# A decoder step's three inner LayerNorms: the mean squared on ScalarE, tiles centered one by one, the next chunk taken by input tiles

## Chip, cores and metric

One Trainium2 chip, one core. The metric is the device time of one execution in microseconds (us); the time of a kernel is the median over several executions.

## The reference

One inference step of a decoder with two layers, for 256 prompt tokens and 8 sample tokens at once (264 columns), width 2048, all in float32. Layer 0 mixes tokens with stick-breaking attention and retention heads, layer 1 with a Mamba-2 mixer; each is followed by a gated feed-forward block with a short convolution. Around each of the four sub-layers stands a residual with a LayerNorm:

```python
def _layer_norm(x, g, b):
    xf = x.astype(jnp.float32)
    mu = jnp.mean(xf, axis=-1, keepdims=True)
    var = jnp.mean(jnp.square(xf - mu), axis=-1, keepdims=True)
    return ((xf - mu) * lax.rsqrt(var + LN_EPS) * g.astype(jnp.float32) + b.astype(jnp.float32)).astype(x.dtype)
...
        x = _layer_norm(DN_ALPHA * x + m, ln1_g[layer], ln1_b[layer])
        f, fc = _conv_ffn(x, fconv0[layer], w_up[layer], conv_w_ffn[layer], conv_b_ffn[layer], w_down[layer])
        ffn_c.append(fc)
        x = _layer_norm(DN_ALPHA * x + f, ln2_g[layer], ln2_b[layer])
```

The matrix products in front of a norm (`m`, `f`) and behind it (`_conv_ffn`, the next mixer) carry nearly all the arithmetic.

## The kernel before

The state `x` lies with features on partitions: 16 tiles of 128 x 264. Every float32 product is made of three matmuls on split operands: `hi` is the weight rounded to the matmul's format and `lo` the remainder, `xh` and `xl` are the same for the input, and TensorE adds `hi*xh`, `hi*xl` and `lo*xh` (L665 to L667, all 128x264) in one of four PSUM banks `acc`.

Weights come in chunks of 1 MB: 4 input tiles (index `k`) by 4 output tiles (index `n`), so 16 groups of three matmuls, 48 in all. SP loads a chunk into `raw`, ScalarE copies it into `hi` (L564), VectorE subtracts to make `lo` in place (L574). A panel of four output tiles takes as many chunks as the input has groups of four tiles. The phases run in a fixed order: `ab`, `out_ab`, `up0`, `down0`, `bc`, `dt`, `ssd`, `out_ssd`, `up1`, `down1`, and the four norms stand behind `out_ab` (l=0), `down0` (l=1), `out_ssd` (l=2) and `down1` (l=3). The first three are the inner norms; behind them the first panel of `up0`, `bc` and `up1` needs all 16 normed tiles, four to a chunk. Each engine has its own program, which Python writes out in order; engines wait for one another with counting semaphores (`wait_ge`, `then_inc`). Nothing is reordered by a scheduler.

`products` (L642) is TensorE's part of a phase. Its inner `body` runs over the chunks of one pass (`j`), the output tiles `n` and the input tiles `k`. With `split` set to a positive number (`up0`, `bc`, `up1`), the first chunk waits for the input tile by tile at n = 0: `x_first` is counted by the low part of tiles 0 to 2, `x_lo` by the last low part of each group of four; the later chunks of the panel wait for `x_lo` of their group (L654 and what follows). All passes are in one loop.

A norm takes this way. The column sums of `x` and of its squares (around a provisional mean that was taken off earlier) are made on TensorE with a matrix of ones: L2382 adds tile n to `aux[1]`, L2388 the tile's squares, which ScalarE made at L1206, to `aux[2]`. The last L2382 counts `ln_total`, the last L2388 `ln_qsum`. Behind them TensorE runs 24 matmuls whose result nobody uses (L2409, written as 12 in float32 and counted as two each). VectorE's `norm` starts at L1804:

- L1804 the remaining mean `lsum` from `aux[1]`; L1806 its square `ldel2`; L1809 the variance `lvar`.
- ScalarE takes the square root of it (L1208), then makes `hi` of a chunk that is wanted soon.
- L1817 centers the first group of four tiles (128x1056); L1838 is the reciprocal of the root.
- Per tile: L1825 scales (`x * gamma * lvar`), ScalarE makes `xh` with the bias added (L1224), VectorE makes `xl` (L1830, the "low part"). The scaling runs one tile ahead of the low part.
- The other groups are centered as a whole and go the same way; in front of the fourth stands L574 for a chunk that is wanted soon.

In the last norm (l=3) there is nothing behind: whole groups are centered (L1817) and scaled (L1822), ScalarE finishes them (L1213), GpSimd stores them.

Of the kernel before, what the change touches and what calls it, by code (L numbers as in the profile page):

```python
# [10 lines left out]
ALU = mybir.AluOpType  # L11
ACT = mybir.ActivationFunctionType
# [35 lines left out]
CK = 4  # L48
# [258 lines left out]
def param_layout():  # L307
# [21 lines left out]
    "ln_delta", "ln_fin", "ln_mean", "ln_norm", "ln_qsum", "ln_sq", "ln_sqrt", "ln_sum", "ln_total", "ln_var",  # L329
# [17 lines left out]
def build(nc, d):  # L347
# [8 lines left out]
    with ctx:  # L356
# [285 lines left out]
        def products(pe, ph, split=None, side=None, front=None, inner=None):  # L642

            def body(i, last=False, front=None):
                for j in range(ph.body):
# [5 lines left out]
                    for n in range(CN):  # L652
                        if kc == 0:
                            pe.wait_ge(drained, i.at(4 * ph.panels, 4 * (ph.panel0 + pb) + n + 1))  # L654
                        for k in range(CK):
                            a = (j % 4 if ph.ring else kc) * CK + k
                            w = slice((k * CN + n) * P, (k * CN + n + 1) * P)
                            out = acc[n][:, 0:T][:, ::-1]
                            if j == 0 and n == 0 and split:
                                if k < CK - 1:  # L660
                                    pe.wait_ge(R["x_first"], (CK - 1) * (split - 1) + k + 1)
                                else:
                                    pe.wait_ge(R["x_lo"], XB * split + 1)
                            xh_k, xl_k = xh[:, a, :][:, ::-1], xl[:, a, :][:, ::-1]
                            pe.matmul(out, hi[:, s, w], xh_k, start=kc == 0 and k == 0, stop=False)  # L665
                            pe.matmul(out, hi[:, s, w], xl_k, start=False, stop=False)  # L666
                            m = pe.matmul(out, lo[:, r, w], xh_k, start=False,  # L667
                                          stop=kc == ph.kc - 1 and k == CK - 1)
                            if last and inner is not None:
                                inner(j, n, k)  # L670
                        if n < 3 and kc == ph.kc - 1:
                            m.then_inc(acc_done, 1)
                        elif n == 3:
                            m.then_inc(used, 1)
# [6 lines left out]
            if front is not None:  # L681
# [238 lines left out]
        def _(act):  # L920
# [275 lines left out]
            def norm(l):  # L1196
# [3 lines left out]
                for n in range(CN):  # L1200
# [5 lines left out]
                    a(lone[l][:, n, :], x[:, FIRST + n, :], ACT.Square).then_inc(R["ln_sq"], 1)  # L1206
                act.wait_ge(R["ln_var"], l + 1)
# [230 lines left out]
        def _(dve):  # L1438
# [361 lines left out]
            def norm(l):  # L1800
# [3 lines left out]
                ts(lsum[:, :], total, -1.0 / D, None, ALU.mult).then_inc(R["ln_delta"], 1)  # L1804
# [904 lines left out]
```

## Time and profile before

| | |
|---|---|
| Time before | 3035.68 us, median of 3 runs (3035.02 to 3036.43) |
| The profiled execution's own time | 3039.1 us |
| Its span | 3037.4 us |
| Granted TensorE clock, mean over the span | 0.996 |
| TensorE busy (PE) | 2991.6 us, 98% |
| VectorE busy (DVE) | 1977.3 us, 65% |
| ScalarE busy (ACT) | 1622.6 us, 53% |
| GpSimd busy (POOL) | 175.6 us, 6% |
| Memory traffic | 202 GB/s over the span |

Times in the views count from the start of the span. In a timeline a row is the start, the duration, the engine, the line, the operation, its tiles (out<-in) and shapes and a count; brackets give idle time just before and what ended it, when there was some. Rows of one kind that follow one another are merged, with the count at the end. Instructions of one engine overlap a little: the next starts before the one in front has ended, so distances are read from start to start. Matmuls overlap most: 0.28 us long, one begins every 0.12 us, and their ends are modelled. The chain that ended last follows the end of the kernel back to what released each step, and gives the shares of the span by engine and by line.

### The profile page before, as it was taken

The page shows a single profiled execution, that of the slowest core. Times are in us where ns is not written, and L with a number is a line of the kernel's source. Part 1 is how long each engine was busy: PE and PEld are TensorE (multiplying, and loading weights), DVE is VectorE, ACT ScalarE, POOL GpSimd, SP SyncE. Part 2 cuts the span into 40 slices and gives each one's busy share as a digit, 9 for nine tenths or more (in the row PEclk, how much of TensorE's full clock was granted, in tenths as well). Part 3 has the DMA queues.
Part 4 walks back from the last instruction along what each step waited for, and adds up shares of the span by engine and source line. Part 5 has one row for each costly group of instructions (what it writes and reads, how often), then busy time and mean ns, then how long its engine had stood idle before and what let it go on. Part 6 is the DMA issues. An engine that isn't in the chain of part 4 may idle for free.

```text
span 3037.4 us, 60261 instructions
## 1 busy us (share of the span) xinstructions
PE 2991.6 (98%) x25064; PEld 2925.2 (96%) x25064; DVE 1977.3 (65%) x2508; ACT 1622.6 (53%) x1735; POOL 175.6 (6%) x317
## 2 busy tenths in 40 slices
PE   9999999999999999999999999999999999999997
PEld 9999899999999999999999998999999999999997
DVE  5455454677665666767767887877786566566665
ACT  4435575545444444545556767775554444445553
POOL 1010101000000000000002222210000000000000
PEclk9999999999999999999999999999999999999998
DMA  7565667544444545554467787875444544455452
GB/s 280 182 239 207 223 217 284 196 153 174 167 179 183 191 166 214 184 180 166 165 225 254 273 294 263 299 263 196 178 161 183 194 166 180 191 196 178 181 192 84
DMA packets 100667, 614.99 MB, mean 202 GB/s; under 512 B 12912, under 2 KB 13184, under 8 KB 39456
## 3 DMA queue, kind: packets, MB, share of 16 engines
q1 hardware_dynamic: 68688, 498.17, 44.2%
q0 software_dynamic: 31824, 114.61, 11.4%
q8 instruction: 115, 1.88, 0.2%
q14 instruction: 40, 0.33, 0.0%
HBM read 575.44 MB, written 37.28 MB: 202 GB/s over the span
## 4 chain that ended last, share of the span: by engine, by line
PE 87%; DVE 7%; DMA 3%; ACT 2%; issue 2%; POOL 0%; DVEq 0%; POOLq 0%; SPq 0%; ACTq 0%
PE acc L665 28%; PE acc L667 27%; PE acc L666 27%; DVE lo L574 2%; DMA extra<-xds 2%; PE aux L2131 1%; DVE x L1817 1%; DVE xl L1830 1%; ACT hi L564 1%; DVE x L1825 1%; ACT xh L1224 0%; DVE pj L1966 0%; PE aux L2216 0%; DVE x L1984 0%; PE aux L2480 0%
## 5 line engine op out<-in xcount | busy, mean ns | idle before, releaser
L665 PE MATMUL acc<-xh,hi 128*128 128x264 f32 x7552 | 2179.6, 289 | 9.1 <-DVE lo L574 3.8
L667 PE MATMUL acc<-xh,lo 128*128 128x264 f32 x7552 | 2146.5, 284 | 0.0
L666 PE MATMUL acc<-xl,hi 128*128 128x264 f32 x7552 | 2143.0, 284 | 0.0
L665 PEld LDWEIGHTS acc<-xh,hi 128*128 128x128 f32 x7552 | 1425.2, 189 | 31.1 <-issue 19.6
L666 PEld LDWEIGHTS acc<-xl,hi 128*128 128x128 f32 x7552 | 1421.8, 188 | 1.8
L667 PEld LDWEIGHTS acc<-xh,lo 128*128 128x128 f32 x7552 | 1422.0, 188 | 0.0
L574 DVE TENSOR_TENSOR lo<-raw,hi 128x2048 fp32r<-128x2048 f32 x473 | 1077.7, 2287 | 373.6 <-ACT hi L564 372.9
L564 ACT ACTIVATE hi<-raw 128x2048 fp32r<-128x2048 f32 x473 | 897.0, 1905 | 485.0 <-DMA raw<-in_w 320.2
L563 ACT ACTIVATE xh<-pj 128x1056 fp32r<-128x1056 f32 x144 | 156.0, 1083 | 335.2 <-PE acc L667 277.1
L571 DVE TENSOR_TENSOR xl<-pj,xh 128x1056 fp32r<-128x1056 f32 x144 | 180.7, 1255 | 199.3 <-ACT hi L564 196.9
L1540 DVE SCALAR_TENSOR_TENSOR stage<-acc,par,stage 128x255 f32<-128x255 f32 x352 | 168.9, 480 | 23.1 <-DVE stage L1540 21.9
L937 ACT ACTIVATE stage<-acc,par 128x264 f32<-128x264 f32 x176 | 100.2, 572 | 130.9 <-PE acc L667 126.5
L971 ACT ACTIVATE pj<-acc 128x264 f32<-128x264 f32 x56 | 21.7, 390 | 78.3 <-PE acc L667 78.2
L820 POOL DMA_DIRECT2D out_fconv<-pj x2 | 1.1, 552 | 1045.7 <-DVE stage L1540 1045.7
L947 ACT ACTIVATE small<-small 128x1 f32<-128x1 f32 x48 | 9.7, 203 | 93.3 <-DVE stage L1540 77.9
L1636 DVE SCALAR_TENSOR_TENSOR x<-x,aux 128x256 f32<-128x256 f32 x64 | 24.1, 418 | 50.0 <-PE aux L2216 50.0
L1873 DVE TENSOR_TENSOR pj<-stage 128x528 f32 (+1 forms) x44 | 31.2, 709 | 38.3 <-ACT stage L1235 38.3
L1966 DVE SCALAR_TENSOR_TENSOR pj<-stage,par,pj 128x255 f32<-128x255 f32 (+2 forms) x96 | 46.2, 481 | 2.3
L1456 DVE SCALAR_TENSOR_TENSOR x<-x,acc 128x264 f32 (+1 forms) x48 | 19.4, 426 | 43.2 <-PE acc L667 43.2
L1984 DVE TENSOR_TENSOR x<-x,extra 128x512 f32<-128x512 f32 x64 | 43.8, 684 | 0.0
L1993 DVE SCALAR_TENSOR_TENSOR x<-extra,pj,x 128x512 f32<-128x512 f32 x32 | 24.0, 749 | 27.8 <-DMA extra<-xds 27.8
L1224 ACT ACTIVATE xh<-x,par 128x264 fp32r<-128x264 f32 x48 | 23.5, 513 | 30.7 <-DVE x L1825 30.7
(287 smaller groups left out, 1628.9 us busy)
## 6 DMA issues: line engine op xcount, KB each, us to landing
raw<-in_w SPq DMA_DIRECT2D x473, 1024.0 KB, 4.9
x<-in_ssm POOLq DMA_DIRECT2D x32, 512.0 KB, 7.8
out_ssms<-x POOLq DMA_DIRECT2D x32, 512.0 KB, 7.7
x<-in_ret POOLq DMA_DIRECT2D x16, 512.0 KB, 5.3
out_rets<-x POOLq DMA_DIRECT2D x16, 512.0 KB, 4.0
x<-in_ck POOLq DMA_DIRECT2D x16, 512.0 KB, 4.3
x<-in_cv POOLq DMA_DIRECT2D x16, 512.0 KB, 5.9
pj<-cumd POOLq DMA_DIRECT2D x32, 256.0 KB, 7.4
```

The lines of the kernel that those rows point to most:

```text
L563: act.activation(xh[:, CK * s:CK * s + CK, :], src[:, CK * kc:CK * kc + CK, :], ACT.Copy)
L564: act.activation(hi[:, ph.hi(j), :], raw[:, r, :], ACT.Copy).then_inc(hi_done, 1)
L571: dve.tensor_tensor(xl[:, CK * s:CK * s + CK, :], src[:, CK * kc:CK * kc + CK, :], xh[:, CK * s:CK * s + CK, :].bitcast(F32), ALU.subtract)
L574: dve.tensor_tensor(lo[:, r, :], raw[:, r, :], hi[:, ph.hi(j), :].bitcast(F32), ALU.subtract).then_inc(lo_done, 1)
L665: pe.matmul(out, hi[:, s, w], xh_k, start=kc == 0 and k == 0, stop=False)
L666: pe.matmul(out, hi[:, s, w], xl_k, start=False, stop=False)
L667: m = pe.matmul(out, lo[:, r, w], xh_k, start=False, stop=kc == ph.kc - 1 and k == CK - 1)
L937: a(dst(q, n), acc[n][:, 0:T], ACT.Identity, bias=col(bias), scale=col(w))\
L1540: ins = stt(y[:, k:SEQ], h[:, 0:SEQ - k], one(w[:, width - 1 - k, :], n), y[:, k:SEQ], ALU.mult, ALU.add)
L1873: tt(v, stage[:, 0:2, :], stage[:, 2:4, :], ALU.mult).then_inc(R["ffn_tile"], 1)
L1966: stt(y[:, k:SEQ], h[:, 0:SEQ - k], scw[:, 3 - k, t:t + 1], y[:, k:SEQ], ALU.mult, ALU.add)\
L1984: tt(v, v, cdbc[:, 8 * g:8 * g + 8, b].unsqueeze(2).to_broadcast([P, 8, HD]), ALU.mult)\
```

## The change

Three edits, all for the inner norms and what follows them:

1. ScalarE squares the mean straight from the bank `aux[1]` (a new `ln_del2`), and VectorE computes the variance first and `lsum` behind it. This holds for all four norms.
2. At the inner norms VectorE centers one tile ahead of the reciprocal instead of four. The other three tiles of the first group are centered one by one, each between the scaling and the low part of the tile ahead of it. Groups two to four and the last norm stay as they were; only the count of `ln_fin` is now 8 a norm.
3. In TensorE's program the first pass of `up0`, `bc` and `up1` is written out in front of the loop, and its first chunk runs over `k` outside and `n` inside, so that every input tile is used for all four output tiles before the next one is waited for.

```diff
-                    for n in range(CN):
-                        if kc == 0:
+                    behind_norm = bool(split) and i.reg is None and j == 0
+                    order = [(n, k) for n in range(CN) for k in range(CK)]
+                    if behind_norm:
+                        order = [(n, k) for k in range(CK) for n in range(CN)]
+                    for n, k in order:
+                        if kc == 0 and k == 0:
                             pe.wait_ge(drained, i.at(4 * ph.panels, 4 * (ph.panel0 + pb) + n + 1))
...
-                            if j == 0 and n == 0 and split:
+                        if behind_norm and n == 0:
...
-            if front is not None:
+            if front is not None or split:
                 body(Step(0), False, front)
                 with pe.Fori(0, whole - 1) as r:
                     body(Step(1, r))
...
                     a(lone[l][:, n, :], x[:, FIRST + n, :], ACT.Square).then_inc(R["ln_sq"], 1)
+                act.wait_ge(R["ln_total"], l + 1)
+                a(ldel2[l], aux[1][:, 0:T], ACT.Square, scale=1.0 / D).then_inc(R["ln_del2"], 1)
                 act.wait_ge(R["ln_var"], l + 1)
...
                 dve.wait_ge(R["ln_total"], l + 1)
-                ts(lsum[:, :], total, -1.0 / D, None, ALU.mult).then_inc(R["ln_delta"], 1)
-                dve.wait_ge(R["ln_delta"], 2 * l + 1)
-                tt(ldel2[l], lsum[:, :], lsum[:, :], ALU.mult).then_inc(R["ln_delta"], 1)
-                dve.wait_ge(R["ln_delta"], 2 * l + 2)
+                dve.wait_ge(R["ln_del2"], l + 1)
                 dve.wait_ge(R["ln_qsum"], l + 1)
                 stt(lvar[l], aux[2][:, 0:T], 1.0 / D, ldel2[l], ALU.mult, ALU.subtract).then_inc(R["ln_var"], 1)
+                ts(lsum[:, :], total, -1.0 / D, None, ALU.mult).then_inc(R["ln_delta"], 1)
+                dve.wait_ge(R["ln_delta"], l + 1)
...
+                def center_tile(t):
+                    tt(x[:, t, :], x[:, t, :], lsum[:, :], ALU.add).then_inc(R["ln_fin"], 1)
...
-                center(0)
+                fin = 8 * l
+                if l == 3:
+                    center(0)
+                else:
+                    center_tile(0)
                 dve.wait_ge(R["ln_sqrt"], l + 1)
                 dve.reciprocal(lvar[l], lvar[l]).then_inc(R["ln_fin"], 1)
...
-                for q in range(XB):
+                scale_tile(0)
+                for t in range(1, CK):
+                    center_tile(t)
+                    low_tile(t - 1)
+                    dve.wait_ge(R["ln_fin"], fin + 2 + t)
+                    scale_tile(t)
+                low_tile(CK - 1)
+                for q in range(1, XB):
                     if q == XB - 1:
                         split_lo(dve, lead[l][3][0], Step(0), 3, None)
-                    if q:
-                        center(q)
-                        dve.wait_ge(R["ln_fin"], 5 * l + q + 2)
+                    center(q)
+                    dve.wait_ge(R["ln_fin"], fin + CK + 1 + q)
                     scale_tile(CK * q)
```

How the order of the instructions moves on VectorE, from the column sum of an inner norm to the end of its first group. Before (L1804 mean, L1806 its square, L1809 variance, L1817 centering, L1838 reciprocal, L1825 scaling, L1830 low part):

```order
L1804 TENSOR_SCALAR lsum<-aux 128x264 [waits ln_total]
L1806 TENSOR_TENSOR pj<-lsum 128x264 [waits ln_delta]
L1809 SCALAR_TENSOR_TENSOR pj<-aux,pj 128x264 [waits ln_qsum,ln_delta]
L1817 TENSOR_TENSOR x<-x,lsum 128x1056
L1838 RECIPROCAL pj<-pj 128x264 [waits ln_sqrt]
L1825 SCALAR_TENSOR_TENSOR x<-x,par,pj 128x264 [waits ln_fin]
L1825 SCALAR_TENSOR_TENSOR x<-x,par,pj 128x264
L1830 SCALAR_TENSOR_TENSOR xl<-x,par,xh 128x264 [waits x_hi]
L1825 SCALAR_TENSOR_TENSOR x<-x,par,pj 128x264
L1830 SCALAR_TENSOR_TENSOR xl<-x,par,xh 128x264 [waits x_hi]
L1825 SCALAR_TENSOR_TENSOR x<-x,par,pj 128x264
L1830 SCALAR_TENSOR_TENSOR xl<-x,par,xh 128x264 [waits x_hi] x2
```

The same place now (L1813 variance, L1814 mean, L1826 centering of one tile, L1851 reciprocal, L1834 scaling, L1839 low part):

```order
L1813 SCALAR_TENSOR_TENSOR pj<-aux,pj 128x264 [waits ln_qsum,ln_del2,ln_total]
L1814 TENSOR_SCALAR lsum<-aux 128x264
L1826 TENSOR_TENSOR x<-x,lsum 128x264 [waits ln_delta]
L1851 RECIPROCAL pj<-pj 128x264 [waits ln_sqrt]
L1834 SCALAR_TENSOR_TENSOR x<-x,par,pj 128x264 [waits ln_fin]
L1826 TENSOR_TENSOR x<-x,lsum 128x264
L1839 SCALAR_TENSOR_TENSOR xl<-x,par,xh 128x264 [waits x_hi]
L1834 SCALAR_TENSOR_TENSOR x<-x,par,pj 128x264 [waits ln_fin]
L1826 TENSOR_TENSOR x<-x,lsum 128x264
L1839 SCALAR_TENSOR_TENSOR xl<-x,par,xh 128x264 [waits x_hi]
L1834 SCALAR_TENSOR_TENSOR x<-x,par,pj 128x264 [waits ln_fin]
```

The scaling of a tile has moved from ahead of the low part of the tile before it to behind it; the centering of that tile stands in its old place.

On TensorE, the start of the first chunk behind an inner norm, before (L665, L666 and L667 are the three matmuls of a group):

```order
L665 MATMUL acc<-xh,hi 128x264 [waits x_first,drained]
L666 MATMUL acc<-xl,hi 128x264
L667 MATMUL acc<-xh,lo 128x264
L665 MATMUL acc<-xh,hi 128x264 [waits x_first]
L666 MATMUL acc<-xl,hi 128x264
L667 MATMUL acc<-xh,lo 128x264
L665 MATMUL acc<-xh,hi 128x264 [waits x_first]
L666 MATMUL acc<-xl,hi 128x264
L667 MATMUL acc<-xh,lo 128x264
L665 MATMUL acc<-xh,hi 128x264 [waits x_lo]
```

and now (L668 to L670 are the same three; the group that waits for `x_first` next comes after these rows):

```order
L668 MATMUL acc<-xh,hi 128x264 [waits x_first,drained,lo_done]
L669 MATMUL acc<-xl,hi 128x264
L670 MATMUL acc<-xh,lo 128x264
L668 MATMUL acc<-xh,hi 128x264 [waits drained]
L669 MATMUL acc<-xl,hi 128x264
L670 MATMUL acc<-xh,lo 128x264
L668 MATMUL acc<-xh,hi 128x264 [waits drained]
L669 MATMUL acc<-xl,hi 128x264
L670 MATMUL acc<-xh,lo 128x264
L668 MATMUL acc<-xh,hi 128x264 [waits drained]
```

The waits for the second, third and fourth input tile have moved from the second, third and fourth group of three matmuls to the fifth, ninth and thirteenth. The second chunk's wait for the whole second group is where it was.

## Rows read from the trace of the kernel before

**Rows 1.** The page's chain that ended last: shares by engine.
```profile
PE 87%; DVE 7%; DMA 3%; ACT 2%; issue 2%; POOL 0%; DVEq 0%; POOLq 0%; SPq 0%; ACTq 0%
```

**Rows 2.** Timeline of VectorE at the first inner norm (start, duration, line).
```profile
683.57 0.43 DVE L1804 TENSOR_SCALAR lsum<-aux 128x264 f32<-128x264 f32 x1 [0.91 <-PE aux L2382]
684.04 0.43 DVE L1806 TENSOR_TENSOR pj<-lsum 128x264 f32<-128x264 f32 x1
684.51 0.43 DVE L1809 SCALAR_TENSOR_TENSOR pj<-aux,pj 128x264 f32<-128x264 f32 x1
684.86 1.25 DVE L1817 TENSOR_TENSOR x<-x,lsum 128x1056 f32<-128x1056 f32 x1
686.02 1.80 DVE L1838 RECIPROCAL pj<-pj 128x264 f32<-128x264 f32 x1
687.86 0.90 DVE L1825 SCALAR_TENSOR_TENSOR x<-x,par,pj 128x264 f32<-128x264 f32 x2
688.93 0.49 DVE L1830 SCALAR_TENSOR_TENSOR xl<-x,par,xh 128x264 fp32r<-128x264 f32 x1 [0.18 <-ACT xh L1224]
689.34 0.49 DVE L1825 SCALAR_TENSOR_TENSOR x<-x,par,pj 128x264 f32<-128x264 f32 x1
...
691.22 0.49 DVE L1830 SCALAR_TENSOR_TENSOR xl<-x,par,xh 128x264 fp32r<-128x264 f32 x1 [0.18 <-ACT xh L1224]
...
696.29 0.49 DVE L1830 SCALAR_TENSOR_TENSOR xl<-x,par,xh 128x264 fp32r<-128x264 f32 x1 [0.18 <-ACT xh L1224]
...
708.62 0.49 DVE L1830 SCALAR_TENSOR_TENSOR xl<-x,par,xh 128x264 fp32r<-128x264 f32 x1 [0.18 <-ACT xh L1224]
```

**Rows 3.** Timeline of TensorE there: the last sum of squares to the fourth chunk.
```profile
683.37 0.61 PE L2388 MATMUL aux<-pj,cons 128*128 128x264 f32 x2
683.82 5.34 PE L2409 MATMUL aux<-cons 128*128 128x256 f32 x24
689.57 0.36 PE L665 MATMUL acc<-xh,hi 128*128 128x264 f32 x1 [0.41 <-DVE xl L1830]
...
696.93 0.36 PE L665 MATMUL acc<-xh,hi 128*128 128x264 f32 x1 [0.16 <-DVE xl L1830]
...
708.49 0.28 PE L667 MATMUL acc<-xh,lo 128*128 128x264 f32 x1
709.26 0.36 PE L665 MATMUL acc<-xh,hi 128*128 128x264 f32 x1 [0.49 <-DVE xl L1830]
```

**Rows 4.** Timeline of TensorE: the fourth chunk's start at the second inner norm.
```profile
1490.04 0.36 PE L665 MATMUL acc<-xh,hi 128*128 128x264 f32 x1 [0.50 <-DVE xl L1830]
```

**Rows 5.** The page's groups of instructions: ScalarE's copy from PSUM (mean ns).
```profile
L971 ACT ACTIVATE pj<-acc 128x264 f32<-128x264 f32 x56 | 21.7, 390 | 78.3 <-PE acc L667 78.2
```

**Rows 6.** Timeline of ScalarE there: the square root, the first two xh tiles.
```profile
684.98 0.52 ACT L1208 ACTIVATE pj<-pj,small 128x264 f32<-128x264 f32 x1 [1.85 <-DVE pj L1809]
...
688.38 0.92 ACT L1224 ACTIVATE xh<-x,par 128x264 fp32r<-128x264 f32 x2 [1.09 <-DVE x L1825]
```

**Rows 7.** Timeline of TensorE: three longer idle times elsewhere in the kernel.
```profile
359.94 0.68 PE L2245 MATMUL aux<-stage,cons 128*128 128x264 f32 x2 [2.17 <-DVE stage L1652]
...
473.10 0.62 PE L2308 MATMUL aux<-x 128*8 128x128 f32 x16 [2.23 <-DMA x<-in_cv]
...
1585.28 0.39 PE L665 MATMUL acc<-xh,hi 128*128 128x264 f32 x1 [1.72 <-DVE lo L574]
```

**Rows 8.** Busy time by stretch behind them (us, engines, PEclk, DMA, GB/s).
```profile
361.30:364.80 3.50, 3.50 (x19) 3.50 (x18) 1.74 (x2) 3.48 (x4) 0.00 (x0) 0.51 0.51 122
474.00:477.40 3.40, 3.40 (x18) 3.40 (x17) 0.00 (x0) 0.97 (x2) 0.53 (x1) 0.50 0.91 333
1585.30:1588.80 3.50, 3.50 (x35) 3.18 (x36) 3.12 (x8) 1.20 (x1) 1.09 (x3) 1.00 0.97 349
```

**Rows 9.** Timeline of VectorE at the last norm.
```profile
3016.03 0.43 DVE L1804 TENSOR_SCALAR lsum<-aux 128x264 f32<-128x264 f32 x1 [0.90 <-PE aux L2382]
...
3017.32 1.25 DVE L1817 TENSOR_TENSOR x<-x,lsum 128x1056 f32<-128x1056 f32 x1
```

More of the change, by code:

```diff
@@ L328 @@
     "ffn_out", "ffn_state_in", "ffn_sum", "ffn_tile", "kv_out", "ln_a", "ln_cen",
-    "ln_delta", "ln_fin", "ln_mean", "ln_norm", "ln_qsum", "ln_sq", "ln_sqrt", "ln_sum", "ln_total", "ln_var",
+    "ln_del2", "ln_delta", "ln_fin", "ln_mean", "ln_norm", "ln_qsum", "ln_sq", "ln_sqrt", "ln_sum", "ln_total", "ln_var",
     "pages_in", "sconv_in", "sconv_out", "small_set", "warm_set",
@@ L651, in body @@
                         pe.wait_ge(R["x_lo"], XB * split + kc + 1)
-                    for n in range(CN):
-                        if kc == 0:
-                            pe.wait_ge(drained, i.at(4 * ph.panels, 4 * (ph.panel0 + pb) + n + 1))
[L655 to L658, printed above, removed]
-                            if j == 0 and n == 0 and split:
[L660 to L670, printed above, removed]
@@ new lines, in body @@
+                    behind_norm = bool(split) and i.reg is None and j == 0
[4 more added lines that the diff above has]
+                        if kc == 0 and k == 0:
+                            pe.wait_ge(drained, i.at(4 * ph.panels, 4 * (ph.panel0 + pb) + n + 1))
+                        a = (j % 4 if ph.ring else kc) * CK + k
+                        w = slice((k * CN + n) * P, (k * CN + n + 1) * P)
+                        out = acc[n][:, 0:T][:, ::-1]
+                        if behind_norm and n == 0:
+                            if k < CK - 1:
+                                pe.wait_ge(R["x_first"], (CK - 1) * (split - 1) + k + 1)
+                            else:
+                                pe.wait_ge(R["x_lo"], XB * split + 1)
+                        xh_k, xl_k = xh[:, a, :][:, ::-1], xl[:, a, :][:, ::-1]
+                        pe.matmul(out, hi[:, s, w], xh_k, start=kc == 0 and k == 0, stop=False)
+                        pe.matmul(out, hi[:, s, w], xl_k, start=False, stop=False)
+                        m = pe.matmul(out, lo[:, r, w], xh_k, start=False,
+                                      stop=kc == ph.kc - 1 and k == CK - 1)
+                        if last and inner is not None:
+                            inner(j, n, k)
+                        if k < CK - 1:
+                            continue
@@ L671, in body @@
                         if n < 3 and kc == ph.kc - 1:
                             m.then_inc(acc_done, 1)
-                        elif n == 3:
+                        elif n == CN - 1:
                             m.then_inc(used, 1)
```

5 lines of the change are left out of this document (3 added, 2 removed).

## Prediction, before the changed kernel ran

> **What bounds the kernel now.** I first read the chain that ended last on the page [rows 1]: 87% of it is TensorE's matmuls and 7% VectorE's work. So an edit off TensorE counts only where TensorE stands still for it, and the seams at the three inner norms are such places. Next the timeline of the first inner norm, engine by engine. VectorE [rows 2] takes up the column sum with L1804 at 683.57 and then works, with holes of 0.18 us at most, until the last L1830, which runs from 708.62 for 0.49 us. TensorE [rows 3] passes the seam with 24 filler matmuls (L2409, 683.82 to 689.16), starts the first chunk at 689.57, the second at 696.93, has the last matmul of the third at 708.49 and starts the fourth at 709.26, for which the row names VectorE's L1830. Second and third chunk together took 11.68 us (696.93 to 708.49 and one step more), 0.12 us a matmul, 5.8 us a chunk. So before the fourth chunk TensorE had about 0.65 us to spare (708.61 to 709.26), and from 683.57 to 709.26 VectorE's queue is the bound. At the second inner norm the fourth chunk starts after the same kind of wait, 0.50 us [rows 4], and the third repeats it. What moves the end of VectorE's queue moves the rest of the kernel, three times.
>
> **The change, part by part (first norm; the others repeat it).**
>
> The front gets shorter. Before, L1804, L1806 and L1809 start at 683.57, 684.04 and 684.51. Now ScalarE squares the mean beside them. No row shows that instruction; below it is the copy of the same 128x264 from PSUM with 390 ns [rows 5], above it the square root with 0.52 us [rows 6]. I take 0.41, near the copy since it has no bias column either: 683.58 to 683.99. The variance step waits for this and for the last sum of squares, which ends about 683.98, and starts at 684.02. The mean comes 0.35 behind (as 684.51 to 684.86) at 684.37; the centering of one tile needs its result, 0.47 from start to start (as 683.57 to 684.04), 684.84; the reciprocal comes 0.35 later, 685.19. The square root, 0.47 behind the variance step and 0.52 long, is done by 685.01 and is hidden. Before, the reciprocal started at 686.02, so 0.83 us are gained (0.73 with the upper price). From it to the first scaling it takes 1.84 us (686.02 to 687.86): now 687.03.
>
> The first group of four tiles gets longer, and this outweighs it. Before, VectorE scaled a tile ahead: while ScalarE made xh of one tile (from 688.38 [rows 6], 0.52 us after the scaling starts, and the low part follows 0.55 later), VectorE scaled the next. The first L1825 starts at 687.86, the low part of its tile at 688.93, 1.07 later, and the scaling behind that at 689.34, 1.48 us after the first. In that time two tiles had been scaled. Now, as the order shows, what stands between a tile's scaling and its low part is the centering of the next tile, and the next scaling comes only behind the low part. So every tile pays the whole 1.48. The last low part starts 3 x 1.48 + 1.07 = 5.51 us after the first scaling, where it started 3.36 after (687.86 to 691.22): 2.15 more. It starts at 692.54 instead of 691.22, **1.32 us later**. The three centerings cost nothing of their own, since they run in the wait for ScalarE; without that cover they would cost 0.35 each.
>
> Behind this nothing changes on VectorE: groups two to four have the same rows as before, 5.07 us for the second (691.22 to 696.29), and the last low part of all starts 17.40 us after the fourth tile's (691.22 to 708.62). So the fourth chunk may start at 709.26 + 1.32 = 710.58.
>
> TensorE. Its first chunk now goes through four matmul groups of each input tile before the next tile. It can start behind the 24 filler matmuls at 689.16; 12 matmuls (1.45 us) a tile meet tiles that come every 1.48 us and lie about 0.5 us ahead, so the stops between tiles go and the chunk ends at about 695.0 (689.16 + 5.8). That is worth nothing: the second chunk needs the second group, ready at 698.10. It starts at about 698.24, after a hole of 3.2 us; the row of before shows 0.16. Then 11.68 us to 709.92, again 0.66 short of 710.58.
>
> The clock. The new hole is longer than any inside the kernel. The trace shows what shorter ones did [rows 7, 8]: after idle times of 2.17 and 2.23 us the granted clock in the stretch behind was 0.51 and 0.50, that is 1.2 GHz, with 19 and 18 matmuls in some 3.4 us where 28 fit; after 1.72 us it stayed at 1.00, 2.4 GHz. Such a stretch costs 1.2 us by the counts (9 to 10 matmuls by 0.12) and 1.7 by the halved clock alone, some 1.5, and the 0.66 us in front of the fourth chunk take up part of it; where part of the stretch lies on the hole itself, it costs less. I take 0.5 us a norm, between 0 and 0.9.
>
> The rest. The last norm squares on ScalarE too, but keeps the centering of four tiles [rows 9]: that started at 3017.32, and the new order, worked out the same way from 3016.03, gives 3017.30. Nothing. The first pass of the next phase is written out instead of being in the loop; no row has a price for that, and I put it at 0, within 0.3 us over all three norms either way (a first matmul behind a wait takes 0.08 more, 0.36 against 0.28). No DMA is added. SP's weight loads wait for a chunk to be used up: the first chunk ends earlier than before, the second 1.3 us later, like everything behind it. GpSimd's queue is not touched. ScalarE's new instruction stands in front of the square root, for which it would wait anyhow.
>
> **Sum.** 1.32 + 0.5 = 1.8 us a norm, 5.4 us over three. The profiled execution (3039.1 us, 3.4 over the median of the runs shown) would go to 3044.5; I put the same step on the median, 3035.7 + 5.4 = **3041.1 us**. A measurement of this kernel tells 0.2% or 6.1 us from no change, so this is a small loss just under that.
>
> **Rivals.**
> - The clock doesn't fall, as after 1.72 us [rows 7, 8]. Then 3 x 1.32 = 4.0 us, 3039.7. Against it: the hole is a good microsecond longer than those that brought it down. It can be so at one norm, hardly at all three.
> - The clock falls at every norm and the stretch lies wholly on matmuls: 3 x (1.32 + 0.9) = 6.7 us, 3042.4. For it: both falls in the trace began behind the hole, on matmuls. Against it: it needs the worst place three times.
> - The split pays its fixed times on the chain, because a centering delays the low part behind it: 0.47 x 3 = 1.4 us more, 3042.5. This is where the rule of the Trainium skill's errata section would lead. Against it: the centering ends some 0.84 us after the scaling's start, the wait at 1.07.
> - The other side: VectorE's period in the first group is not 1.48 but as short as before (3.36 us over the four tiles). Then the 0.83 us of the front come through at all three seams: 2.5 us less, 3033.2. It decides at a period of 1.04 us a tile: below that the first group is done before 691.71 as now. The same holds if the change does nothing at the fourth chunk because TensorE is late there anyway, which the wait in [rows 3] speaks against.
>
> **Chances.** The forecast (4.4 to 6.1 us more) 0.43; no fall 0.17; full price at every norm 0.30; the split on the chain 0.07; the other side 0.03. Slower by over 0.2%: 0.30 + 0.07 = 0.37. Faster by over 0.2% would need more than the 2.5 us of the last rival, 0.02 for what I don't see. The rest, 0.61, within 0.2%. The range goes from 3 us more, below the case without a fall, to 7.3 more, above both dear ones: 3038.7 to 3043.0.
>
> **What would show it.** In the changed profile the reciprocal should start some 0.8 us nearer to the column sum; in the first group scaling should follow scaling every 1.48 us; TensorE should run its first chunk without stops and then stand for about 3.2 us before the second, with the granted clock at 0.50 for a stretch behind it at two or three of the norms; and the fourth chunk should start 1.3 us later after the column sum than before. A period near 1 us, or a second chunk that starts without a hole, would make the prediction wrong.

## The result and the profile after

The changed kernel takes 3044.65 us in the median of 11 runs (3039.78 to 3046.84); the kernel before, in as many runs beside it, 3035.68 us (3035.02 to 3040.84). The ratio is 1.0026 with a 95% interval of 1.0018 to 1.0033, so it is slower, by 9.0 us in the medians and 7.6 us in the means. The forecast was 5.4 us more, and the time lies above the range. The profiled execution took 3045.1 us with a span of 3043.5 us, 6.1 us more than the span of before; the granted clock over it was 0.994 where it was 0.996.

The page's busy times and its chain that ended last, after:

```profile
PE 2991.8 (98%) x25064; PEld 2930.2 (96%) x25064; DVE 1976.6 (65%) x2513; ACT 1625.2 (53%) x1739; POOL 175.6 (6%) x317
...
PE 91%; DVE 4%; DMA 2%; ACT 1%; issue 1%; POOL 0%; DVEq 0%; POOLq 0%; SPq 0%; ACTq 0%
```

No engine does noticeably more or less than before. VectorE's share of the chain fell from 7% [rows 1] to 4% and TensorE's rose to 91%. That is no gain. About half of the fall, 37 of 79 us, lies at the three seams: there the chain passes to TensorE at the second chunk already, because TensorE itself is late at the fourth. The other half lies between 1500 and 2100 us, in work that the change doesn't touch.

VectorE at the first inner norm, after (timeline, as in [rows 2]):

```profile
684.32 0.43 DVE L1813 SCALAR_TENSOR_TENSOR pj<-aux,pj 128x264 f32<-128x264 f32 x1 [1.45 <-PE aux L2407]
684.67 0.42 DVE L1814 TENSOR_SCALAR lsum<-aux 128x264 f32<-128x264 f32 x1
685.13 0.43 DVE L1826 TENSOR_TENSOR x<-x,lsum 128x264 f32<-128x264 f32 x1
685.48 1.80 DVE L1851 RECIPROCAL pj<-pj 128x264 f32<-128x264 f32 x1
687.31 0.49 DVE L1834 SCALAR_TENSOR_TENSOR x<-x,par,pj 128x264 f32<-128x264 f32 x1
687.72 0.42 DVE L1826 TENSOR_TENSOR x<-x,lsum 128x264 f32<-128x264 f32 x1
688.39 0.49 DVE L1839 SCALAR_TENSOR_TENSOR xl<-x,par,xh 128x264 fp32r<-128x264 f32 x1 [0.24 <-ACT xh L1231]
688.80 0.48 DVE L1834 SCALAR_TENSOR_TENSOR x<-x,par,pj 128x264 f32<-128x264 f32 x1
...
692.83 0.50 DVE L1839 SCALAR_TENSOR_TENSOR xl<-x,par,xh 128x264 fp32r<-128x264 f32 x1 [0.58 <-ACT xh L1231]
...
710.24 0.49 DVE L1839 SCALAR_TENSOR_TENSOR xl<-x,par,xh 128x264 fp32r<-128x264 f32 x1 [0.18 <-ACT xh L1231]
```

Distances are best taken from the first of the 24 filler matmuls, which starts at 683.82 before [rows 3] and at 684.02 after. The reciprocal comes 1.46 us behind it (2.20 before), the first scaling 1.83 us after the reciprocal, the second scaling 1.49 us after the first, and the last low part of the group 8.81 us behind the filler (7.40 before). It is 1.41 us later, and so is the last low part of the norm, 17.41 us on. The single-tile centering (687.72) ends before ScalarE is done: VectorE still waits 0.24 us behind it.

TensorE in the same place, after, and its waits before the second chunk at the second and third inner norm (timeline):

```profile
684.02 5.34 PE L2428 MATMUL aux<-cons 128*128 128x256 f32 x24
689.03 0.46 PE L668 MATMUL acc<-xh,hi 128*128 128x264 f32 x1
...
698.54 0.36 PE L668 MATMUL acc<-xh,hi 128*128 128x264 f32 x1 [3.33 <-DVE xl L1839]
698.74 0.34 PE L669 MATMUL acc<-xl,hi 128*128 128x264 f32 x1
698.88 0.42 PE L670 MATMUL acc<-xh,lo 128*128 128x264 f32 x1
699.10 0.42 PE L668 MATMUL acc<-xh,hi 128*128 128x264 f32 x1
...
711.76 0.28 PE L668 MATMUL acc<-xh,hi 128*128 128x264 f32 x1
...
1481.12 0.56 PE L668 MATMUL acc<-xh,hi 128*128 128x264 f32 x1 [3.34 <-DVE xl L1839]
...
2255.50 0.56 PE L668 MATMUL acc<-xh,hi 128*128 128x264 f32 x1 [3.33 <-DVE xl L1839]
```

The first chunk runs from 689.03 without a stop, then TensorE stands for 3.33 us. The fourth chunk starts at 711.76 with no wait at all, where before it waited 0.49 us [rows 3]. The matmuls behind the hole begin every 0.22 us instead of every 0.12. The stretches around the hole show why (columns as in [rows 8]):

```profile
695.10:698.50 3.40, 0.11 (x1) 0.00 (x0) 3.05 (x8) 2.55 (x6) 0.00 (x0) 1.00 0.52 202
698.80:702.20 3.40, 3.40 (x18) 3.40 (x18) 3.18 (x7) 2.13 (x5) 0.00 (x0) 0.50 0.18 72
1480.50:1487.30 6.80, 6.17 (x28) 6.21 (x29) 6.41 (x11) 5.17 (x12) 0.00 (x0) 0.50 0.21 87
1487.30:1490.70 3.40, 3.40 (x30) 3.40 (x30) 3.18 (x5) 0.72 (x2) 0.00 (x0) 1.00 0.00 0
2255.30:2258.70 3.40, 3.20 (x14) 3.23 (x15) 3.18 (x7) 2.21 (x6) 0.00 (x0) 0.50 0.31 128
```

The granted clock is 0.50, the 1.2 GHz level, at all three norms: for 3.4 us at the first and third, for 6.8 us at the second, where the low stretch begins some 0.6 us before the hole's end.

The stop of 2.17 us, behind which the clock fell in the trace of before [rows 7, 8], stands in this trace too, and here the clock stayed up behind it (timeline of TensorE, and the stretch behind):

```profile
361.74 0.68 PE L2264 MATMUL aux<-stage,cons 128*128 128x264 f32 x2 [2.18 <-DVE stage L1659]
...
361.70:365.10 3.40, 3.36 (x26) 3.33 (x27) 0.23 (x1) 3.36 (x5) 0.00 (x0) 1.00 0.60 196
```

In the traces of all 13 runs named here, before and after included, this stop (2.16 to 2.18 us) was followed by the low clock in 3, and the other one of [rows 7], at some 474 us (1.91 to 2.47 us), in 8, at 1.91 us in one and not at 2.38 us in another. So what the prediction read as the work of such a stop was one of two outcomes. The hole of 3.33 us is another case: behind it the clock fell each time that it was profiled.

From the timelines, the start of the second, the fourth and the fifth chunk (the fifth is the first of the next panel) behind the first filler matmul (us, at norms 1 / 2 / 3), and how far these seams moved in all at the fifth chunk:

| kernel | second chunk | fourth chunk | fifth chunk | all three, against before |
|---|---|---|---|---|
| before | 13.11 (norm 1) | 25.45 / 25.45 / 25.44 | 31.48 / 31.31 / 31.47 | |
| after | 14.52 (norm 1) | 27.74 / 28.99 / 27.66 | 33.52 / 34.77 / 33.45 | +7.5 |

The rest of the span moved by -1.5 us, which leaves the span's difference of 6.1 but for rounding: +0.20 ahead of the first norm, -0.24 and -1.40 between the norms, -0.03 from the fifth chunk behind the third norm to the end. The last norm, in that piece, cost nothing (769.07 before, 769.04 after).

### The profile page after: what moved, and what is told of

It is laid out like the page before. It is cut to its first block, busy times and chain, and to the rows that moved or that the text cites. A ratio compares the mean times of both kernels' runs of the same rounds, so it can differ in the third digit from the quotient of the medians.

```text
span 3043.5 us, 60184 instructions
## 1 busy us (share of the span) xinstructions
PE 2991.8 (98%) x25064; PEld 2930.2 (96%) x25064; DVE 1976.6 (65%) x2513; ACT 1625.2 (53%) x1739; POOL 175.6 (6%) x317
## 4 chain that ended last, share of the span: by engine, by line
PE 91%; DVE 4%; DMA 2%; ACT 1%; issue 1%; POOL 0%; DVEq 0%; POOLq 0%; SPq 0%; ACTq 0%
PE acc L668 29%; PE acc L670 28%; PE acc L669 28%; DVE lo L574 1%; PE aux L2150 1%; DMA extra<-xds 1%; PE aux L2499 0%; PE aux L2480 0%; ACT hi L564 0%; PE aux L2235 0%; DVE xl L1839 0%; ACT xh L1231 0%; DVE x L1834 0%; PE aux L2248 0%; DMA x<-in_cv 0%
## 5 line engine op out<-in xcount | busy, mean ns | idle before, releaser
L668 PE MATMUL acc<-xh,hi 128*128 128x264 f32 x7552 | 2181.2, 289 | 15.3 <-DVE xl L1839 10.0
L670 PE MATMUL acc<-xh,lo 128*128 128x264 f32 x7552 | 2149.0, 285 | 0.0
L668 PEld LDWEIGHTS acc<-xh,hi 128*128 128x128 f32 x7552 | 1428.0, 189 | 33.2 <-issue 24.8
L670 PEld LDWEIGHTS acc<-xh,lo 128*128 128x128 f32 x7552 | 1424.6, 189 | 0.0
L1995 DVE TENSOR_TENSOR raw<-raw 128x384 f32<-128x384 f32 x64 | 34.0, 553 | 6.4 <-ACT raw L1362 6.4
```

What stands on the lines that cost most here:

```text
L670: m = pe.matmul(out, lo[:, r, w], xh_k, start=False, stop=kc == ph.kc - 1 and k == CK - 1)
L1995: tt(wsb[h % 2], esb[h % 2], cbm, ALU.mult).then_inc(R["head_w"], 1)
```

## The experiments

The theory was the prediction's: VectorE's first group is longer because scaling now waits behind the low part, and TensorE's reordered first chunk gathers small stops into a hole after which the clock falls. The rivals: TensorE's new program costs by itself; the fall is due to the sum of the waits, not to the one hole; the written-out pass costs.

**One half at a time.** The changed kernel with TensorE's `products` of before:

```diff
-                    order = [(n, k) for n in range(CN) for k in range(CK)]
-                    if behind_norm:
-                        order = [(n, k) for k in range(CK) for n in range(CN)]
-                    for n, k in order:
+                    for n in range(CN):
...
-            if front is not None or split:
+            if front is not None:
```

> The changed kernel with TensorE's program of before: first chunk by output tiles, all passes in the loop; the norm's VectorE and ScalarE parts stay as changed. Theory (the longer first group on VectorE costs 1.3 to 1.4 us a norm, the rest of the loss is the clock that falls because TensorE now waits in one hole of 3.3 us): the waits spread over the first chunk again, about 1.1 us in front of each tile and under 0.6 us before the second chunk, the clock stays up at the norms, the fourth chunk starts 26.85 us after the fillers instead of 25.45, and the time is 3 x 1.4 = 4.2 us over before, about 3040. Rival (the written-out pass or the order by input tiles costs TensorE time of its own): the same 4 us. Rival (the clock falls for the sum of the waits, however they are cut): 7 us or more over before, as the changed kernel.

Measured: 3041.74 us (3039.3 to 3043.42, 11 runs) against 3036.02, ratio 1.0017 [1.0008, 1.0026]. The fourth chunk starts at 27.09 / 28.49 / 26.86. At the third norm the clock stays up, and 26.86 is the chain's delay alone, +1.42. At the first two it fell, although the waits were spread, so the expectation that it stays up holds at one norm of three. TensorE's timeline at the first norm:

```profile
691.79 0.39 PE L665 MATMUL acc<-xh,hi 128*128 128x264 f32 x1 [0.68 <-DVE xl L1834]
...
693.27 0.39 PE L665 MATMUL acc<-xh,hi 128*128 128x264 f32 x1 [0.85 <-DVE xl L1834]
...
694.76 0.59 PE L665 MATMUL acc<-xh,hi 128*128 128x264 f32 x1 [0.85 <-DVE xl L1834]
```

and the stretches there and at the second norm:

```profile
690.70:694.30 3.60, 1.67 (x10) 1.03 (x8) 2.54 (x7) 1.54 (x3) 0.00 (x0) 0.99 0.00 0
694.30:697.70 3.40, 2.94 (x13) 2.94 (x14) 3.18 (x6) 0.93 (x2) 0.00 (x0) 0.51 0.02 5
1475.90:1482.70 6.80, 5.98 (x27) 5.98 (x28) 6.13 (x11) 3.69 (x9) 0.00 (x0) 0.50 0.00 0
```

Three stops of 0.68 to 0.85 us brought the clock down just as one long hole does, at two norms of three, and once for 6.8 us. On this point the rival was partly right: a hole isn't needed. VectorE's slower period makes the stops; TensorE's new order only decides whether they come as three or as one.

The other half, the kernel before with the new `products`:

```diff
-                    for n in range(CN):
+                    for n, k in order:
...
-            if front is not None:
+            if front is not None or split:
```

> The kernel before with TensorE's new program alone: first pass written out, first chunk by input tiles. Theory: VectorE's queue is that of before, so the fourth chunk still starts 25.45 us after the fillers; the first chunk ends at 11.5 us, and a hole of about 1.5 us stands before the second, shorter than the 1.72 us after which the clock stayed up. No change, 0 us, within 0.5. Rival (the new TensorE program costs time of its own): 3 us or more over before, a fourth chunk later than 25.6 us without a low clock. If the clock falls after the hole of 1.5 us as well: 1 to 2 us over before.

Measured: 3037.09 us (3034.88 to 3041.88) against 3036.02, ratio 1.0005 [0.9996, 1.0014]. TensorE's starts of the second and the fourth chunk:

```profile
696.63 0.36 PE L668 MATMUL acc<-xh,hi 128*128 128x264 f32 x1 [1.28 <-DVE xl L1835]
...
708.97 0.36 PE L668 MATMUL acc<-xh,hi 128*128 128x264 f32 x1 [0.50 <-DVE xl L1835]
```

The hole is 1.28 us, the granted clock stays at its upper level at all three norms, and the fourth chunk starts at 25.45 as before. The reordered chunk alone gains and costs nothing up to the fourth chunk. The fifth starts 0.1 us later at the first and the third norm. The mean of the runs lies 1.9 us above before, which these seams don't show (more on this below).

**The hole filled.** The changed kernel with 7 more float32 filler matmuls (counted as 14), whose result nobody uses, in the hole at the inner norms:

```diff
+                    if bool(split) and i.reg is None and j == 1:
+                        for _ in range(7):
+                            pe.matmul(aux[3][:, 0:2 * P], ones, cons[:, :], start=True, stop=True)
                     pe.wait_ge(lo_done, i.at(ph.body, ph.chunk0 + j + 1))
```

> The changed kernel with 7 more filler matmuls (counted as 14, 3.1 us) before the second chunk at the three inner norms; their result is not used. Theory (the hole brings the clock down): the hole of 3.3 us is filled but for 0.2 us, the clock stays up, the second chunk starts where it did, the fourth at 26.85 us, and the time falls by 3 to 5 us to about 4.2 us over before, 3040. Rival (the loss is VectorE's or the new order's alone, the low clock is an accident): the time stays at 3044 or rises, since work is added.

Measured: 3041.33 us (3038.12 to 3044.8) against 3036.02, ratio 1.0018 [1.0009, 1.0027]. TensorE's timeline at the first norm:

```profile
694.88 3.18 PE L650 MATMUL aux<-cons 128*128 128x256 f32 x14
698.37 0.36 PE L671 MATMUL acc<-xh,hi 128*128 128x264 f32 x1 [0.31 <-DVE xl L1842]
...
710.71 0.36 PE L671 MATMUL acc<-xh,hi 128*128 128x264 f32 x1 [0.50 <-DVE xl L1842]
```

and the stretches from the end of the first chunk to the fourth, at the three norms:

```profile
694.70:710.70 16.00, 15.20 (x113) 14.32 (x113) 14.85 (x28) 9.79 (x21) 0.00 (x0) 1.00 0.50 192
1476.70:1492.70 16.00, 15.20 (x114) 14.33 (x112) 14.86 (x28) 9.80 (x21) 0.00 (x0) 1.00 0.49 189
2248.40:2264.40 16.00, 15.19 (x114) 14.32 (x112) 14.85 (x28) 9.82 (x21) 0.00 (x0) 1.00 0.49 194
```

Work that nobody uses makes the seams shorter: the clock is 1.00 throughout, the wait of 0.50 us before the fourth chunk is back (the row of before has 0.49 [rows 3]), and that chunk starts at 26.86 / 26.84 / 26.85, the fifth at 32.98 / 32.71 / 32.98. This splits the seams' 7.5 us: the chain alone 1.50 + 1.40 + 1.51 = 4.4 us, the clock 0.54 + 2.06 + 0.47 = 3.1 us (the changed kernel minus this one, at the fifth chunk). The times point the same way, 1.0018 against 1.0026 and, in the repeat below, 1.0032 for the changed kernel, but their intervals overlap; the split rests on the seams.

**Scaling one tile ahead again**, the rest of the change as it is:

```diff
                 scale_tile(0)
+                center_tile(1)
                 for t in range(1, CK):
-                    center_tile(t)
-                    low_tile(t - 1)
                     dve.wait_ge(R["ln_fin"], fin + 2 + t)
                     scale_tile(t)
+                    if t < CK - 1:
+                        center_tile(t + 1)
+                    low_tile(t - 1)
```

> The changed kernel with the scaling of a tile put ahead of the low part of the tile before it again (single tiles centered in between, all else as changed). Theory (that one place in VectorE's order makes the first group 1.2 us longer and so the hole): the last low part of the first group starts 4.3 us after the first scaling instead of 5.5, the hole before the second chunk shrinks from 3.5 to about 2.2 us, the fourth chunk may start at 25.6 us after the fillers. At 2.2 us the clock can fall at some of the norms: 0.5 us over before where it doesn't, up to 4 where it does. Rival (the loss is from centering by single tiles or from TensorE's order): 6 us or more over before, as the changed kernel.

Measured: 3039.14 us (3036.12 to 3041.6) against 3036.76, ratio 1.0009 [0.9999, 1.0018]. VectorE's timeline:

```profile
687.52 0.49 DVE L1834 SCALAR_TENSOR_TENSOR x<-x,par,pj 128x264 f32<-128x264 f32 x1
...
688.39 0.49 DVE L1834 SCALAR_TENSOR_TENSOR x<-x,par,pj 128x264 f32<-128x264 f32 x1
...
691.78 0.50 DVE L1839 SCALAR_TENSOR_TENSOR xl<-x,par,xh 128x264 fp32r<-128x264 f32 x1 [0.18 <-ACT xh L1231]
```

The second scaling follows the first after 0.87 us (1.06 in the mean over the four tiles), and the last low part comes 4.26 us after the first scaling where the changed kernel needs 5.52 and the kernel before 3.36 [rows 2]. The hole on TensorE shrinks to 1.63 us, the clock doesn't fall, and the fourth chunk starts at 25.60 / 25.58 / 25.58. With one tile of lead the loss at the seams is down to 0.6 us in all; but now the centerings stand in the open: the group is 0.90 us longer than before, and what the front gained (0.74) doesn't quite pay for it. The mean of the runs lies 2.3 us above before, 1.7 more than the seams show; this version has the written-out pass too.

**The first pass written out**, alone, in the kernel before and by output tiles as there:

```diff
-            if front is not None:
+            if front is not None or split:
...
-                            if j == 0 and n == 0 and split:
+                            if j == 0 and n == 0 and split and i.reg is None:
```

> The kernel before with the first pass of the three phases written out ahead of the loop and nothing else (first chunk by output tiles). The run with TensorE's new program alone had its mean 1.9 us over before while its fourth chunks started where they did before. If written-out code costs time somewhere (code loading, the entry into the loop): 1 to 2 us over before, seen as gaps without a releaser or a longer way between the norms. If the 1.9 us are the spread between executions, or come from the hole of 1.45 us that the order by input tiles makes: no change, within 0.7 us.

> The first pass written out and nothing else, once more. If writing out costs something: its mean again 1.7 us over before. If not: within 0.7 us of before.

Measured: 3037.84 us (3035.93 to 3042.51) against 3036.76, ratio 1.0007 [0.9998, 1.0016]; again, 3039.42 us (3033.59 to 3042.9) against 3036.4, ratio 1.0007 [0.9997, 1.0016]. The fourth chunk stays at 25.45, and the fifth starts at 31.57 / 31.31 / 31.58, later by 0.1 us at two norms. Both means lie about 2 us above the kernel before, and neither interval excludes no difference. Inconclusive.

**The changed kernel once more**, with no edit:

> The changed kernel once more, for the clock at three more holes and for the time beside the other runs. Theory: every hole of 3.5 us brings the clock down; where the low stretch begins behind the hole or within its last 0.2 us it is 3.4 us long and the fifth chunk starts about 2.0 us later than before, where it begins with more of the hole left it is 6.8 us long and the fifth chunk starts about 3.5 us later. So 7 to 10 us over before in all. Rival (the long stretch of 6.8 us was an accident): three stretches of 3.4 us, 6 us over before.

Measured: 3045.78 us (3042.92 to 3049.13, 6 runs) against 3036.76, ratio 1.0032 [1.002, 1.0044]. The stretches with the low clock:

```profile
699.90:703.30 3.40, 3.40 (x18) 3.40 (x17) 3.04 (x8) 2.38 (x6) 0.00 (x0) 0.50 0.01 2
1481.50:1484.90 3.40, 3.40 (x18) 3.40 (x17) 3.19 (x8) 1.91 (x6) 0.00 (x0) 0.50 0.08 29
2252.90:2256.30 3.40, 2.89 (x13) 2.92 (x14) 3.19 (x6) 2.39 (x6) 0.00 (x0) 0.51 0.38 159
```

The clock fell at all three norms again, but each time for 3.4 us, and the seams came to +6.1 us. The rule put forward for the doubled stretch failed: at the third norm the low clock began 0.5 us before the hole's end and lasted 3.4 us. The fall is the rule with this hole (6 of 6 in the two profiles). How often the stretch is doubled, two profiles don't tell, and this one is of the fastest of the 6 runs (3042.92, against a median of 3045.78). The granted clock of every run is on record: 0.9943 in the mean of the first 11 runs and 0.9942 in these 6, 0.9964 to 0.9966 in the kernel before. My estimate from these rounded values is 13 to 14 us more at the half clock in an execution, where three stretches of 3.4 us make 10.2 and the first profile's three 13.7. So about one doubled stretch in an execution is likely, if stops elsewhere bring the clock down as often as before.

**A shorter front without the longer group.** The kernel before, with the square and the mean made by ScalarE from the bank; VectorE begins with the variance and centers four tiles as before:

```diff
+                act.wait_ge(R["ln_total"], l + 1)
+                a(ldel2[l], aux[1][:, 0:T], ACT.Square, scale=1.0 / D).then_inc(R["ln_del2"], 1)
+                a(lsum[:, :], aux[1][:, 0:T], ACT.Copy, scale=-1.0 / D).then_inc(R["ln_delta"], 1)
                 act.wait_ge(R["ln_var"], l + 1)
...
-                ts(lsum[:, :], total, -1.0 / D, None, ALU.mult).then_inc(R["ln_delta"], 1)
-                dve.wait_ge(R["ln_delta"], 2 * l + 1)
-                tt(ldel2[l], lsum[:, :], lsum[:, :], ALU.mult).then_inc(R["ln_delta"], 1)
-                dve.wait_ge(R["ln_delta"], 2 * l + 2)
+                dve.wait_ge(R["ln_del2"], l + 1)
```

> The kernel before with the mean and its square both made on ScalarE from the bank at all four norms, four tiles centered as before and the scaling one tile ahead as before, TensorE as before. Theory (VectorE's queue up to the last low part is what sets the fourth chunk): the reciprocal starts 0.45 to 0.5 us earlier, the fourth chunk follows by as much at each inner norm, the last norm ends 0.5 us earlier: 1.8 to 2.0 us less than before, about 3033.8. Rival (TensorE or ScalarE sets the fourth chunk): nothing at the inner norms and 0.5 us less at the last, 3035.2.

> Mean and square on ScalarE, all else as before, once more beside the two others: the fourth chunk 0.4 us earlier at each inner norm, the last norm 0.35 us shorter, 1.5 to 2.2 us less than before. If the first measurement was luck: within 0.7 us of before.

Measured: 3034.0 us (3031.41 to 3035.36) against 3036.02, ratio 0.9991 [0.9982, 1.0]; again, 3035.67 us (3031.84 to 3038.85) against 3036.4, ratio 0.9994 [0.9985, 1.0003]. VectorE's front and TensorE's start of the fourth chunk:

```profile
685.35 0.43 DVE L1807 SCALAR_TENSOR_TENSOR pj<-aux,pj 128x264 f32<-128x264 f32 x1 [1.42 <-PE aux L2387]
685.70 1.25 DVE L1815 TENSOR_TENSOR x<-x,lsum 128x1056 f32<-128x1056 f32 x1
686.86 1.80 DVE L1837 RECIPROCAL pj<-pj 128x264 f32<-128x264 f32 x1
```

```profile
710.11 0.36 PE L665 MATMUL acc<-xh,hi 128*128 128x264 f32 x1 [0.49 <-DVE xl L1828]
```

Two VectorE instructions are gone from the chain. With the first filler at 685.08 the reciprocal comes after 1.78 us (2.20 before) and the fourth chunk after 25.03, 0.42 earlier; from the fifth chunk behind the third norm to the end it is 0.37 us less (768.70), since the last norm gains too. The profiles thus show some 1.6 us, and the two ratios lie on the edge of what can be told from none. Only this version and the next, which contains it, have point estimates below the kernel before.

Together with the written-out pass (both diffs above):

> The version with mean and square on ScalarE, and the first pass of the three phases written out in addition. Three runs with the pass written out had means 1.7 to 2.3 us over before although their seams stood still or moved by 0.6 us at most; the two without it had no such rest. If writing out costs 1.7 us: 0.5 us less than before. If those rests are spread between executions: 2 us less than before, as the version without it.

Measured: 3035.4 us (3033.41 to 3038.02) against 3036.4, ratio 0.9995 [0.9986, 1.0004]. Beside the same front without it, run next to it (0.9994), the written-out pass shows no cost, unlike in the two measurements above.

**A third engine for the centering.** The shorter front, with the last group centered by GpSimd beside VectorE:

```diff
+            def center_last(l):
+                pool.wait_ge(R["ln_delta"], l + 1)
+                v = x[:, FIRST:KT, :]
+                pool.tensor_tensor(v, v, lsum[:, :].unsqueeze(1).to_broadcast([P, CK, T]), ALU.add)\
+                    .then_inc(R["ln_gp"], 1)
...
-                    if q:
+                    if q == XB - 1:
+                        dve.wait_ge(R["ln_gp"], l + 1)
+                    elif q:
```

> The version with mean and square on ScalarE (fourth chunk at 25.03 us) with the last group's centering (1.25 us on VectorE) moved to idle GpSimd at the inner norms. Theory (VectorE's queue is the bound until TensorE's own 24.37 us): the fourth chunk starts at about 24.4 us after the fillers, 1 us earlier than before at each inner norm, 3.5 us less than before in all, about 3032.3. Rival (GpSimd's centering is slow, or slows VectorE beside it): VectorE's rows between the first and the third group get longer, or it waits for GpSimd in front of the last group, and the time is that of the version without it, 3034, or more.

Measured: 3039.57 us (3037.33 to 3045.16) against 3036.76, ratio 1.0013 [1.0004, 1.0022]. VectorE's and GpSimd's rows at the first norm, and TensorE's wait that follows from them:

```profile
684.72 3.53 DVE L1825 TENSOR_TENSOR x<-x,lsum 128x1056 f32<-128x1056 f32 x1
```

```profile
684.70 2.42 POOL L827 TENSOR_TENSOR x<-x,lsum 128x1056 f32<-128x1056 f32 x1 [168.56 <-ACT lsum L1219]
```

```profile
691.72 0.36 PE L665 MATMUL acc<-xh,hi 128*128 128x264 f32 x1 [2.27 <-DVE xl L1838]
```

A miss. The centering of four tiles took 3.53 us instead of 1.25, just where the chain begins; TensorE stood 2.27 us before the first chunk (2.17 and 2.18 at the other norms), and the clock fell at all three norms. Both centerings started together, and VectorE's ended 1.13 us behind GpSimd's (688.25 against 687.12), about its own length alone. The Trainium skill (SBUF — State Buffer, "Who interferes with whom") says that a VectorE instruction with two inputs in SBUF contends with a GpSimd instruction that reads SBUF, and that this contention is an exclusive lock. The durations here agree with it: 1.13 us of the 3.53 are left behind GpSimd's end. No run has GpSimd's centering by itself.

## Why the prediction was wrong, step by step

**The bound** was right: VectorE's queue sets the fourth chunk, and what delays its end delays the rest, three times. The filled hole shows that without the clock: +1.41 us at the fourth chunk. In the changed kernel itself the low clock makes TensorE the later of the two there.

**The front** gained 0.74 us, not 0.83. The square on ScalarE took 0.39 us, as taken, but the variance step started 0.15 us after its end (684.17 to 684.32), not 0.03. The row names TensorE's last sum of squares as what it waited for, which ended at 684.19, so the 0.15 can belong to either. **The first group** was right: 1.49 us from scaling to scaling (1.48 forecast), 5.52 us from the first scaling to the last low part (5.51). So the chain's term was 1.41 us at the fourth chunk where 1.32 was forecast, and at the fifth 4.4 us over three norms where 4.0 stood in the sum. The rival with the centerings on the chain fell: each centering of a tile ended 0.24 us before VectorE's wait for ScalarE did. In the version that scales ahead, where that cover is gone, they do lengthen the group. The Trainium skill's rule that many small tiles pay a fixed time each (VectorE: DVE Perf Modes, the section on the TRN2 errata) agrees with the busy times here, 4 x 0.43 against 1.25 us; it added nothing to the chain of the changed kernel.

**TensorE** did what was said: a first chunk without stops, then a hole of 3.33 us (3.2 forecast), and the low clock behind it at all three norms.

**The clock's price** is the step that failed: "I take 0.5 us a norm, between 0 and 0.9". At the fifth chunk it was 0.54, 2.06 and 0.47 us. At norms 1 and 3 the low stretch is 3.4 us as in [rows 8], and the 0.5 is met, in part by luck: at the fourth chunk, for which the sum was made, the clock cost 0.88 and 0.81 us (the changed kernel minus the filled one), the top of the range, and the rest comes back before the fifth, since the fourth chunk takes 5.8 us in the changed kernel and 6.1 in the filled one. At norm 2 the stretch was 6.8 us, and cost more than twice what the range allowed. The clause that "where part of the stretch lies on the hole itself, it costs less" fell in that case: the stretch there began some 0.6 us before the hole's end, and the low clock went on for as long again. I had taken the length of the two low stretches in the trace of before for the only one. The second profile of the changed kernel has 0.54, 0.81 and 0.34 (1.7 us), so the term varies between executions, from about the forecast (1.5) to twice it, and by my estimate from the granted clock of all runs the average execution lies nearer to the first profile. The upper end of the range rested on 0.9 at each norm, and left no room for that.

**The written-out pass** at "0, within 0.3 us" stays open. By the chain (4.4) and the clock (1.7 to 3.1) the change costs 6.1 to 7.5 us at the seams. The measured difference is 7.6 us in the means and 9.0 in the medians, and 9.0 in both in the repeat. At the seams the pass adds 0.1 us at two of three norms. Behind the first norm and behind the third the profiles exclude more: from the fifth chunk to the second norm all versions take 748.97 to 749.30 us, and from the third norm's fifth chunk to the end those with the pass are level with the same front without it to 0.2 us. What varies is the stretch from the second norm's fifth chunk to the third norm: 740.99 us before, 739.59 after, and between 736.25 and 742.44 in the experiments, with the pass and without. That is more than the term in question, so it can't be read from one profile. The means do lean one way: taken against what the seams and the last stretch of its own profile show, each of the eight measurements of kernels with the pass lies 0.1 to 2.9 us higher, the four without it between 0.7 lower and 0.4 higher. But in the pair with the shorter front the two means are equal. So 1 to 2 us for the pass is possible and not shown; where they would arise isn't known.

**The last norm** at nothing was right (769.07 to 769.04). **The other side** decided at a period of 1.04 us; it was 1.49. With scaling one tile ahead again it was 1.06 in the mean, and the seams came to +0.6 us in all: about the point that was named.

## What to carry to other kernels

Where a tile goes from VectorE to ScalarE and back, the step that feeds ScalarE should run one tile ahead of the step that waits for it: without that lead each seam here grew by 1.4 us, though its front was 0.74 us shorter. On TensorE, a loss of time in waits has a second price behind it, the clock: look at the granted clock after each seam, fill a hole of some 3 us with matmuls if it can't be closed, and keep a range for the low stretch being twice as long as the one seen. Whether a stop of some 2 us brings the clock down can't be read from one trace: compare the same stop in several. To shorten a chain, take instructions out of the queue that bounds it (the mean and its square here, 0.42 us at the fourth chunk of the first norm) and leave the order behind them alone.

## What the runs showed of the hardware that was not expected

- After the same hole of 3.33 us the low clock lasted 3.4 us in five cases and 6.8 us in one. What tells them apart isn't settled: in the long case the low stretch began some 0.6 us before the hole's end, but in the second profile one that began some 0.5 us ahead lasted 3.4 us.
- The clock also fell where no single stop was over 0.85 us (three of 0.68 to 0.85 us, at two norms of three), while single stops of 1.28 and 1.63 us left it at its upper level at all three norms, and the 1.72 us of [rows 7] did in all 13 traces. Between these and the hole the outcome varies for one and the same stop: 2.17 us brought the clock down in 3 of 13 traces, 2.17 to 2.27 us in front of the first chunk at 3 of 3 norms.
- VectorE and GpSimd adding on the same 128x1056 shape at once: 3.53, 3.43 and 3.44 us on VectorE at the three norms instead of 1.25.
